# Router bookkeeping moved behind the norm of each tile, the first token gathers into the expert block, and the first four tiles turned in four banks

## The diff under test

In VectorE's loop `choose`, `place` and `keep_table` now stand behind the norm of the same tile, `keep_table` one tile later. TensorE's `rank` and `tell` come one tile later, and at the end `tell(2)` stands behind both last routes. The first four token gathers are issued in the expert block, ahead of the first `down_weights`, and the waits for the stores of hm and for ids on GpSimd are gone (SyncE still waits for the stores in the block). The first four tiles are turned in banks 4 to 7, without a wait for the copy of the tile before. The dense fallback, which does not run here, waits for one gather less.

```diff
--- before.py
+++ after.py
@@ -1021,7 +1021,6 @@
                 table_ok = sem(c1, "table_ok")
                 pick_ok = sem(c1, "pick_ok")
                 picked = sem(c1, "picked")
-                ids_ok = sem(c1, "ids_ok")
                 widx_ok = sem(c1, "widx_ok")
                 with nc.Block() as block:
                     @block.sync
@@ -1094,11 +1093,6 @@
                         e.wait_ge(widx_ok, 1)
                         weight_rows(e, wgb_d, 0, wg0, w0_in[0])
                         weight_rows(e, wub_d, 0, wu0, w0_in[1])
-                        for i in range(4):
-                            e.wait_ge(hm_out[i], 16 * 4)
-                        e.wait_ge(ids_ok, 1)
-                        for t in range(4):
-                            token_rows(e, t)
 
                     @block.vector
                     def _(e):
@@ -1200,12 +1194,6 @@
                                                 in1=xt[tk % 2][:, hf * 512:(hf + 1) * 512], op=ALU.add).then_inc(x2_ok, 1)
                             if tk == 0:
                                 e.wait_ge(const_in, 16 * 9)
-                            if tk >= 6 and tk % 4 == 2:
-                                choose(tk // 4 - 1)
-                            if tk >= 6 and tk % 4 == 3:
-                                place(tk // 4 - 1)
-                            if tk >= 8 and tk % 4 == 1:
-                                keep_table(tk // 4 - 2)
                             e.wait_ge(rooted, tk + 1)
                             e.reciprocal(out=ssc[:, tk:tk + 1], in_=ssc[:, tk:tk + 1]).then_inc(rs_ok, 1)
                             e.wait_ge(rs_ok, tk + 1)
@@ -1214,6 +1202,12 @@
                                 e.wait_ge(hmb_ok, tk - 1)
                             e.scalar_tensor_tensor(out=hm32[tk % 2][:], in0=x2[:, tk, :], scalar=ssc[:, tk:tk + 1], in1=gbf[:],
                                                    op0=ALU.mult, op1=ALU.mult).then_inc(hm_ok, 1)
+                            if tk >= 8 and tk % 4 == 2:
+                                keep_table(tk // 4 - 2)
+                            if tk >= 6 and tk % 4 == 2:
+                                choose(tk // 4 - 1)
+                            if tk >= 6 and tk % 4 == 3:
+                                place(tk // 4 - 1)
                         keep_table(2)
                         choose(3)
                         order_experts()
@@ -1221,7 +1215,7 @@
                         room_left()
                         keep_table(3)
                         e.wait_ge(picked, 1)
-                        e.tensor_copy(out=ids[:], in_=banks[2][:, 64:64 + NT]).then_inc(ids_ok, 1)
+                        e.tensor_copy(out=ids[:], in_=banks[2][:, 64:64 + NT])
 
                     @block.tensor
                     def _(e):
@@ -1287,14 +1281,14 @@
                                 turn_hm(tk - 1)
                             if tk >= 2:
                                 route(tk - 2)
-                            if tk >= 6 and tk % 4 == 2:
+                            if tk >= 6 and tk % 4 == 3:
                                 rank(tk // 4 - 1)
-                            if tk >= 8 and tk % 4 == 0:
+                            if tk >= 8 and tk % 4 == 1:
                                 tell(tk // 4 - 2)
                         turn_hm(15)
                         route(14)
+                        route(15)
                         tell(2)
-                        route(15)
                         e.wait_ge(chosen, 4)
                         mm_group(e, banks[2][:, 0:16], [(onesb[:], Mb[:, tp, :]) for tp in range(16)]).then_inc(ranked, 1)
                         rank(3)
@@ -1465,6 +1459,8 @@
                             e.wait_ge(sp["downed"], 2 * FIRST[r - 1])
                         weight_rows(e, wdb_d, r, wdb[r % 2], sp["wd_in"][r % 2])
 
+                    for t in range(4):
+                        token_rows(e, t)
                     down_weights(0)
                     for r in range(1, NEXP):
                         for t in range(FIRST[r], FIRST[r + 1]):
@@ -1502,6 +1498,10 @@
                         e.wait_ge(yg_used, 2 * tk + 2)
                         act_final(e, tk)
 
+                def x_bank(t):
+
+                    return banks[4 + t] if t < 4 else banks[7]
+
                 def turns(r):
 
                     if r >= NEXP:
@@ -1514,7 +1514,7 @@
                         r, j, m = slot_tile(t)
                         e.wait_ge(xg_turned, t + 1)
                         e.tensor_copy(out=xgT[r % 2][:, :, 128 * j:128 * j + m],
-                                      in_=banks[7].bitcast(BF16).rearrange("p (c t) -> p c t", c=8)[:, :, 0:m]).then_inc(xgT_ok, 1)
+                                      in_=x_bank(t).bitcast(BF16).rearrange("p (c t) -> p c t", c=8)[:, :, 0:m]).then_inc(xgT_ok, 1)
 
                     for t in range(FIRST[1]):
                         keep_x(t)
@@ -1551,9 +1551,9 @@
                     def turn_x(t):
                         m = slot_tile(t)[2]
                         e.wait_ge(xg_in[t % 4], 16 * (t // 4 + 1))
-                        if t >= 1:
+                        if t >= 4:
                             e.wait_ge(xgT_ok, t)
-                        pTv = banks[7].bitcast(BF16)
+                        pTv = x_bank(t).bitcast(BF16)
                         for c in range(8):
                             last = e.transpose(out=pTv[:, c * 128:c * 128 + m], in_=xg[t % 4][0:m, c * 128:(c + 1) * 128],
                                                identity=identb[0:m, 0:m])
@@ -1595,8 +1595,6 @@
                     for tk in range(16):
                         if tk >= 4:
                             e.wait_ge(dm_turned, tk - 3)
-                        else:
-                            e.wait_ge(dm_in[tk], 16)
                         e.dma_start(out=xg[tk % 4][:], in_=hm_d[tk * 128:(tk + 1) * 128, :]).then_inc(dm_in[tk % 4], 16)
                     for ex in range(NEXP):
                         dense_weights(e, de, ex)
@@ -1649,7 +1647,7 @@
 
                 def dense_pe(e):
                     for tk in range(16):
-                        e.wait_ge(dm_in[tk % 4], 16 * (tk // 4 + 2))
+                        e.wait_ge(dm_in[tk % 4], 16 * (tk // 4 + 1))
                         if tk >= 2:
                             e.wait_ge(dm_kept, tk - 1)
                         pTv = banks[6 + tk % 2].bitcast(BF16)
```

## What the kernel has to compute

```python
# per layer; x: (4, 4096, 1024) float32
h = rmsnorm(x); p = h @ W_in
x = x + concat(diff_attention(p), forgetting_attention(p)) @ W_out
hm = rmsnorm(x)
g_logits = hm @ wg_r + bg_r                 # 4 groups of 4 experts
g_w, g = top_k(softmax(g_logits), 1)
sel = (hm @ we_r + be_r)[group g]           # the 4 logits of that group
top_v, top_i = top_k(sel, 2)
weights = g_w * softmax(top_v)              # two experts for each token
for e in range(16):
    a = silu(hm @ w_gate[e]) * (hm @ w_up[e])
    y += combine[:, e] * (a @ w_down[e])
out = rmsnorm(x + y)
```

## Baseline

| what | value |
|---|---|
| time, median of 3 runs | 1508.91 us (1508.84 to 1508.94) |
| span of the profiled execution, slowest core | 1504.9 us |
| spans of the 8 cores | 1489.5 to 1504.9 us |
| PE, DVE, ACT, POOL busy | 80%, 48%, 52%, 22% |

### Its profile

One profiled execution on the slowest core, in us unless ns is written; L12 is line 12 of the kernel. 1 busy time (PEld: TensorE's weight loads), 2 busy tenths in 40 slices (PEclk: granted clock), 3 DMA queues, 4 the chain that ended last, 5 costly groups with the idle time before them and its releaser, 6 DMA issues. The chain is left out here.

```text
span 1504.9 us, 32057 instructions; the slowest of 8 cores (1489.5 to 1504.9 us)
## 1 busy us (share of the span) xinstructions
PE 1200.5 (80%) x11394; PEld 707.5 (47%) x11394; DVE 715.1 (48%) x1597; ACT 786.7 (52%) x1068; POOL 335.1 (22%) x410
## 2 busy tenths in 40 slices
PE   0899998999999799997887888699728999897300
PEld 0344444666656544444444444366524555565200
DVE  1566661656555641116474646146533333332277
ACT  1244446999989722128999999544302222221122
POOL 0233332111111101111111111011113333332270
PEclk9999998999999989997989989899858999999755
DMA  8433312777767625656777667533127899999597
GB/s 176 118 126 113 87 55 43 87 93 93 84 81 92 71 44 70 68 72 85 87 84 86 85 84 86 122 128 99 64 84 218 292 295 321 297 305 296 188 313 279
DMA packets 74990, 205.89 MB, mean 137 GB/s; under 512 B 11024, under 2 KB 18192, under 8 KB 68688
## 3 DMA queue, kind: packets, MB, share of 16 engines
q0 software_dynamic: 51104, 136.62, 50.0%
q1 hardware_dynamic: 23728, 67.17, 13.2%
HBM read 228.41 MB, written 84.41 MB: 208 GB/s over the span
## 5 line engine op out<-in xcount | busy, mean ns | idle before, releaser
L209 PE MATMUL pair<-s_QT,s_KT 64*128 64x256 bf16 (+1 forms) x2304 | 234.5, 280 | 51.5 <-ACT s_PTf L190 41.3
L190 ACT ACTIVATE s_PTf<-pair 128x1024 bf16<-128x1024 f32 (+1 forms) x288 | 263.6, 1036 | 10.2 <-PE pair L209 8.8
L190 ACT ACTIVATE s_PT<-pair 128x1024 bf16<-128x1024 f32 (+1 forms) x288 | 262.0, 1030 | 11.0 <-PE pair L209 10.5
L659 PE MATMUL bank<-s_V,s_PT 128*128 128x129 bf16 x2240 | 179.7, 224 | 8.4 <-DVE s_PT L200 5.9
L659 PEld LDWEIGHTS bank<-s_V,s_PT 128*128 128x128 bf16 x2240 | 129.7, 99 | 68.6 <-issue 68.0
L209 PEld LDWEIGHTS pair<-s_QT,s_KT 64*128 64x128 bf16 x2304 | 80.4, 95 | 114.2 <-issue 83.4
L895 PE MATMUL bank<-s_Vp,s_PTf 128*128 128x65 bf16 x2240 | 126.5, 201 | 8.4 <-DVE s_PTf L200 6.6
L895 PEld LDWEIGHTS bank<-s_Vp,s_PTf 128*128 128x128 bf16 x2240 | 91.1, 101 | 74.2 <-issue 73.7
L155 PE MATMUL bank<-s_Otok,s_hT 128*128 128x512 bf16 x512 | 120.8, 380 | 0.0
L1358 ACT ACTIVATE s_sg<-pair 128x288 f32<-128x288 f32 (+7 forms) x64 | 28.4, 444 | 137.2 <-PE pair L155 137.2
L1363 DVE TENSOR_TENSOR s_aT<-s_sg,pair 128x288 bf16<-128x288 f32 (+7 forms) x64 | 31.7, 496 | 131.0 <-PE pair L155 131.0
(11 more groups left out here) (218 smaller groups left out, 1875.3 us busy)
## 6 DMA issues: line engine op xcount, KB each, us to landing
ys_scratch<-s_ysb SPq DMA_DIRECT2D x36, 512.0 KB, 10.2
s_Otok<-xb SPq DMA_DIRECT2D x32, 512.0 KB, 4.0
wg_scratch<-wg POOLq DMA_DIRECT2D x64, 256.0 KB, 5.3
wu_scratch<-wu POOLq DMA_DIRECT2D x64, 256.0 KB, 5.3
wd_scratch<-wd POOLq DMA_DIRECT2D x64, 256.0 KB, 5.7
s_xc<-xb SPq DMA_DIRECT2D x16, 512.0 KB, 3.6
out<-s_xgT SPq DMA_DIRECT2D x16, 512.0 KB, 8.8
hm_scratch<-s_hmb SPq DMA_DIRECT2D x16, 256.0 KB, 2.1
```

The costliest lines, as they stand in the source:

```text
L190: e.activation(out=PT[:, g % RING, :].rearrange("p (z n) -> p z n", z=2)[:, :, 0:n], in_=pairs[g % 2][:, :].rearrange("p (z n) -> p z n", ...
L209: mm = e.matmul(out=banks[2 * (g % 2) + z][:, k * 256:(k + 1) * 256 - q0], lhsT=KT[64 * z:64 * z + 64, st["d"], kb * 128:(kb + 1) * 128], ...
L659: mm = e.matmul(out=banks[4 + 2 * (u % 2) + z][:, q * 129:(q + 1) * 129], lhsT=PT[:, g % RING, at0:at0 + 128], rhs=V[:, st["kb"] + k, st[" ...
```

## A guess before measuring

Bounds: TensorE's chain over the 16 router tiles and the empty stretch between router and expert block. Router 13 us plus boundary 3 us sum to 16 us, giving 1493 us, range 1485 to 1502 us.

## Timing with the edit

Faster: a run takes 0.92% less time than it did.

| | before | after |
|---|---|---|
| median time | 1508.94 us (5 runs) | 1495.93 us (5 runs, 1491.61 to 1498.54) |
| ratio after/before | | 0.9908, 95% interval 0.9882 to 0.9933 |
| span of the profiled execution, slowest core | 1504.9 us | 1490.8 us |
| spans of the 8 cores | 1489.5 to 1504.9 us | 1472.0 to 1490.8 us |

The kernel is 0.9% faster, 13.0 us by the medians. Disturbed runs are left out of every ratio; there was one here (before, 1553.32 us) and more on the two chips of the experiments, which is why of those only ratios are given.

The account below looks back on a forecast made before the run.

Parts of the forecast that it names:

- Router, step 1: Router: choosing fits beside the next projection, so 5.3 us of rank-product waits for s_Mb go; 2 us for half-clock projections.
- Router, step 2: Router: placing, about 5.5 us, delays each next residual sum 0.6 to 1 us, leaving about 6 of 9.0 us gained.
- The 13 us: Router in all: 5.3 us of s_Mb waits, 2 us of slow projections, about 6 of 9.0 us waiting for s_hm.
- Router, step 3: Router's end: last choosing must wait for a tell product now behind the last route; nothing counted for that reordering.
- Boundary: Router to expert block: first gather near 1122.4, fourth landing about 1130.7, gate and up near 1132.8 instead of 1135.8: 3 us.
- The other half of the step: Router to expert block: fourth gather, 3.8 us behind the first, lands after 4.5 us; turn and copy take 1.7 us.
- The strongest way to slower: Boundary lasts as long from ids, gathers and landing add 6 us, placing stalls cancel choosing's gain: 1515 us; slower, 0.04.

## Afterwards

### Why the prediction was right, and where its steps were not

The prediction gave 1493 us (1485 to 1502) and faster; the kernel took 1495.93 us. The direction held, but both terms missed, in opposite directions: it gave the router 13 us, measured 5.3 us, and the boundary between router and expert block 3 us, measured 5.5 us. That the sum came near is partly luck: 16 us were forecast, the two terms measured 10.8 us together, and the median moved by 13.0 us, of which 1.9 us are placed nowhere in the trace.

**The main causes.** Two gains of like size. First, tile 15's norm no longer stands behind a placing of 5.4 us, and everything at the router's end hangs on that norm. With the placing at tile 15 alone put back ahead of the norm, the norm ended 4.6 us later, out of the 5.6 us that the whole change gained up to there. The choosing, which no longer stands ahead of tile 14's norm, gives about 1.4 us: the interval from tile 13's norm to tile 14's fell from 8.3 to 6.9 us. Second, the end of the router block waits until the gathers that are in flight have landed, and the change leaves none of the token gathers in flight there. Before, the trace has landings of the fourth gather on four cores, at 1115.8, 1126.8, 1118.6 and 1126.2 us; GpSimd's next instruction started at 1117.6, 1128.6, 1120.4 and 1128.0 us, 1.8 us behind each. Slowest core, the fourth gather's row of the DMA view (count, us from its issue at 1120.81 us to landing) and GpSimd's next instruction:

```profile
s_xg<-hm_scratch,s_ids POOLq DMA_INDIRECT x1, 5.4
```

```profile
1128.01 1.00 POOL L943 DMA_INDIRECT s_wdb<-wd_scratch,s_widx  x1 [6.19 <-issue]
```

With one gather alone put back into the router block, the next one started 6.2 us behind the ids, and on the four cores that recorded the landing 1.7 us behind it, whether the landing took 3.3 or 5.5 us. In the changed kernel the first gather starts 1.5 us behind the ids. Moving the gathers alone into the expert block shortened the stretch from ids to the first gate product by 4.4 us of the 5.5 us.

**Router, step 1: the choosing would fit beside the next projection and give back 5.3 us of waits. Not in this form.** TensorE's waits for the choice (s_Mb) did vanish. But VectorE works in order, and behind the norm the choosing (3.9 us) holds back the next residual sum. The interval from tile 6's norm to tile 7's became 8.5 us, against 6.5 us for a plain tile: 1.2 us norm, 3.9 us choosing, 3.4 us residual, root and the start of the next norm. Against it stands that tile 6's norm no longer waits for the choosing: the interval before it fell from 8.0 to 6.5 us. The same step gave 2 us for two projections that had run partly at half clock, 4.69 and 5.30 us on the slowest core (granted clock 0.77 and 0.68). Both did become 3.6 us at 1.00, but the projections behind the two middle placings became 6.22 and 5.29 us (0.57 and 0.68), each after a wait of about 3 us. Above the undisturbed 3.62 us the slow projections took 2.8 us before and 4.3 us after: the 2 us did not come.

**Router, step 2: placing costs the middle groups only 0.6 to 1 us. This is the step that failed.** Measured is an interval of 10.6 us, 4.1 us over a plain tile: 1.2 us norm, 6.0 us placing, 3.4 us residual, root and norm. Of the 6.0 us 0.7 us are one addition that took longer beside GpSimd's cast of the normed tile (0.94 instead of 0.23 us). TensorE waits 3.2 us for the residual before its projection. I had left out that the placing used to run while ScalarE squared and took the root (on the slowest core the root was ready at 1018.9 us, in the middle of a placing that ended at 1022.6 us); behind the norm there is nothing that it overlaps with on VectorE's own chain. So the two middle groups, 32.2 and 31.4 us before, took 31.9 and 31.7 us after. Putting these two placings back ahead of the norm, with the rank products before the turn, changed the end of tile 15's norm by only 0.9 us. The 13 us counted waits of TensorE as gains in all three groups; where the loop is a ring through VectorE, a wait that is taken out on one side comes back on the other.

**Router, step 3: nothing for the order of the last routes and the tell product. Right.** From the end of tile 15's norm to the last choosing it was 9.7 us before and 10.0 us after. TensorE had stood idle for 3.3 us and both routes ran at a granted clock of 0.50, which is 1.2 GHz, as before. The Trainium skill, "TensorE: Matmul & The Clock Gate", What's actually happening, has the idle or cold array at 1.2 GHz and the warm one at 2.4 GHz; the trace agrees, 3.4 us for a route here against 1.86 us in the loop. The tell product at 1087.49 us waited for the second route; its operands had been ready since 1084.9 us.

**Boundary: a gain of 3 us, mis-sized.** The step took the 5.9 us between the last gather's issue and the first turn for the price of leaving the block, and kept it. It was mostly landing time: without token gathers in flight, leaving takes 1.5 us to the first gather. The other half of the step held: the gathers then stand in the open, and the last turn waits for the fourth (4.6 us from its start to landing on the slowest core; the prediction had 4.5 us), so of the 9.3 us by which GpSimd enters the expert block earlier (1.5 us behind the ids instead of 10.8 us) the issues of four gathers and their landing take back 3.8 us. The four banks, which the prediction gave no price of their own, add little in this place: with them alone the first gate product came 3.5 us earlier, but on top of the moved gathers only 1.1 us, as the turns now wait for landings.

**The strongest way to slower** needed the boundary to last as long from the ids as before. GpSimd's first instruction in the expert block came 1.5 us behind the ids instead of 10.8 us, so that way was not open; the placings did stall the projections for as much as the choosing freed.

### What to carry to other kernels

Look for gathers in flight at the end of a block: if the block's end waits for landings, an early issue inside it buys little. Here the first gather moved from 0.8 to 1.5 us behind the ids, and with the gathers alone moved the first gate product came 4.4 us earlier. When work on an in-order engine is moved behind the instruction that feeds the others, count what it then stands in front of and what it used to overlap with; in a loop it may give nothing, and at the last round, where nothing follows, all of it. Don't add up waits of one engine over a ring of engines.

### What the hardware showed that I had not expected

The first GpSimd instruction behind the end of the router block stood 1.8 us behind the landing of the last of four indirect gathers (4 cores of the kernel before, and 8 more in two experiments that left the gathers there) and 1.7 us behind the landing of a single one (4 cores). With one gather in the router block, TensorE's first turn on the core where it landed late (1110.4 us) came at 1111.66 us, so it was held too. Whether this is a wait of GpSimd's own or of the queue was not tried.

Small VectorE instructions grew while GpSimd's cast of the normed tile ran. On the slowest core of the changed kernel the second addition of a placing (line 1137) took 0.94 us beside the cast of 1014.80 to 1015.84 us, and ended 0.08 us behind it; the same addition took 0.23 us at 1097.57 us, with no cast beside it:

```profile
1097.57 0.23 DVE L1137 TENSOR_TENSOR s_ct_slotf<-s_ct_slotf,s_ct_okf 128x64 f32<-128x64 f32 x1
```

In a choosing the comparison of the group maxima (line 1114) took 0.73 us beside a cast and 0.17 us at 1089.44 us. In the loop the new order puts the first steps of choosing and placing beside that cast each time, on all 8 cores, at 0.4 to 0.7 us more each. In the kernel before neither stood beside a cast, and they took 0.17 to 0.18 and 0.22 to 0.23 us every time. The Trainium skill, "GPSIMD Engine Reference", Specifications, says that GpSimd shares its SBUF interfaces with VectorE and contends with instructions that have two SBUF inputs; both of these have two, and the trace agrees.
